# SSM and router stages of a two-layer decoder step: another order of the work, products of the identity in TensorE's queue, and router logits from unscaled data

**Trace summary.** How to read it: one execution, slowest core, us unless ns; L and a number is a source line. 1 busy time by engine, 2 the same in 40 slices (tenths; PEclk the granted TensorE clock), 3 DMA queues, 4 the chain that set the end, 5 groups by cost and what they waited for, 6 DMA issues and landing times.

```text
span 1624.5 us, 23515 instructions
## 1 busy us (share of the span) xinstructions
PE 1505.5 (93%) x8247; PEld 1283.9 (79%) x8248; DVE 1253.0 (77%) x1522; ACT 995.7 (61%) x1299; POOL 120.5 (7%) x142
## 2 busy tenths in 40 slices
PE   2589989999898879999999999998999999999995
PEld 1578989999777868888887888887888888888884
DVE  7844655553557469999987989987989989999993
ACT  3443444433466347777766777766777767777772
POOL 3971103000100000000000000000000000000000
PEclk9589989999999989999999999999999999999997
DMA  2004579555423229999987999987999998999980
GB/s 102 27 1 163 185 131 311 181 182 182 156 78 137 94 93 368 364 369 352 364 320 293 364 361 360 364 318 296 363 367 350 367 341 326 366 364 354 366 326 28
DMA packets 61947, 423.66 MB, mean 261 GB/s; under 512 B 8302, under 2 KB 8454, under 8 KB 11665
## 3 DMA queue, kind: packets, MB, share of 16 engines
q1 hardware_dynamic: 58784, 412.37, 67.1%
q0 software_dynamic: 3056, 9.85, 3.0%
HBM read 415.31 MB, written 6.88 MB: 260 GB/s over the span
## 4 chain that ended last, share of the span: by engine, by line
PE 89%; DVE 7%; ACT 3%; issue 1%; DMA 0%; SPq 0%; DVEq 0%; ACTq 0%
PE ps L1670 26%; PE ps L1672 25%; PE ps L1671 25%; PE ps L1889 2%; PE ps L1902 2%; PE ps L1500 1%; PE ps L1558 1%; PE ps L1589 1%; PE ps L1915 1%; PE ps L1590 1%; PE ps L1536 1%; ACT TM L613 1%; PE ps L1857 0%; DVE rstd L939 0%; DVE AM L1065 0%
## 5 line engine op out<-in xcount | busy, mean ns | idle before, releaser
L1178 DVE TENSOR_TENSOR WL<-raw,WH 128x1024 fp32r<-128x1024 f32 x774 | 906.4, 1222 | 126.9 <-ACT WH L650 126.4
L650 ACT CAST WH<-raw 128x1024 fp32r<-128x1024 f32 x774 | 772.9, 1049 | 181.2 <-PE ps L1672 181.1
L1670 PE MATMUL ps<-WH,XEH 128*128 128x512 f32 x896 | 362.3, 404 | 9.7 <-issue 8.2
L1672 PE MATMUL ps<-WH,XEL 128*128 128x512 f32 x896 | 353.3, 394 | 0.0
L1671 PE MATMUL ps<-WL,XEH 128*128 128x512 f32 x896 | 351.7, 393 | 0.0
L1670 PEld LDWEIGHTS ps<-WH,XEH 128*128 128x128 f32 x896 | 169.5, 189 | 44.8 <-issue 8.6
L1672 PEld LDWEIGHTS ps<-WH,XEL 128*128 128x128 f32 x896 | 169.5, 189 | 42.8
L1671 PEld LDWEIGHTS ps<-WL,XEH 128*128 128x128 f32 x896 | 169.8, 190 | 35.4
L1670 PE MATMUL ps<-WH,AFH 128*128 128x512 f32 x448 | 178.1, 398 | 0.0
L1671 PE MATMUL ps<-WL,AFH 128*128 128x512 f32 x448 | 176.9, 395 | 0.0
L1672 PE MATMUL ps<-WH,AFL 128*128 128x512 f32 x448 | 176.8, 395 | 0.0
(11 more groups left out here) (358 smaller groups left out, 1777.0 us busy)
## 6 DMA issues: line engine op xcount, KB each, us to landing
raw<-in_we SPq DMA_DIRECT2D x336, 1024.0 KB, 5.1
raw<-in_wd SPq DMA_DIRECT2D x51, 1024.0 KB, 4.9
bias_rows<-SC POOLq DMA_DIRECT2D x1, 3072.0 KB, 37.1
BIAS<-bias_rows POOLq DMA_DIRECT2D x16, 128.0 KB, 8.6
U<-in_xu SPq DMA_DIRECT2D x1, 1280.0 KB, 7.7
X<-in_xT SPq DMA_DIRECT2D x1, 1056.0 KB, 10.0
out_yT<-XN SPq DMA_DIRECT2D x2, 528.0 KB, 2.7
out_ks<-KCT POOLq DMA_DIRECT2D x1, 1024.0 KB, 8.3
```

Source lines behind the costliest of these rows:

```text
L650: a.copy(WH[tile[2] % SPLIT][:, cols], raw[slot_][:, cols]).then_inc(sem("hi_made"), 1)
L1178: v.tensor_tensor(WL[tile[2] % SPLIT][:, cols], raw[tile[2] % RING][:, cols], WH[tile[2] % SPLIT][:, cols].bitcast(F32), ALU.subtract).the ...
L1670: t_.matmul(out, sh, mh, start=first, stop=False)
L1672: return t_.matmul(out, sl, mh, start=False, stop=last)
```

**Old kernel.**

- median of 3 runs: 1626.13 us
- the profiled execution: 1626.27 us, span 1624.5 us
- PE, DVE, ACT, POOL busy: 1505.5, 1253.0, 995.7, 120.5 us
- chain that ended last, by engine: PE 89%, DVE 7%, ACT 3%, issue 1%
- granted TensorE clock, mean: 0.959
- HBM: 260 GB/s over the span

**Computes.**

```python
def rmsnorm(x, g):
    xf = x.astype(jnp.float32)
    y = xf * lax.rsqrt(jnp.mean(xf * xf, axis=-1, keepdims=True) + EPS)
    return (y * g.astype(jnp.float32)).astype(x.dtype)
...
def moe_swiglu(h, w_router, w_gu, w_down):
    logits = jnp.einsum('btd,de->bte', h, w_router, preferred_element_type=jnp.float32)
    top_v, top_i = lax.top_k(logits, TOP_K)
    gates = jax.nn.softmax(top_v, axis=-1)
    comb = jnp.einsum('btk,btke->bte', gates, jax.nn.one_hot(top_i, N_EXPERTS, dtype=jnp.float32))
    out = jnp.zeros(h.shape, jnp.float32)
    for e in range(N_EXPERTS):
        out = out + comb[..., e:e + 1] * swiglu(h, w_gu[e], w_down[e]).astype(jnp.float32)
...
def s5_mixer(u, h0, a_re, a_im, log_dt, b_re, b_im, c_re, c_im, d_skip, w_glu):
    ...
    bu = lax.complex(jnp.einsum('btgh,gph->btgp', uf, jnp.real(b_bar)),
                     jnp.einsum('btgh,gph->btgp', uf, jnp.imag(b_bar)))
    ...
    _, h = lax.associative_scan(_ssm_combine, (a, bu), axis=1)
    y = (jnp.einsum('btgp,ghp->btgh', jnp.real(h), c_re) - jnp.einsum('btgp,ghp->btgh', jnp.imag(h), c_im))
    y = y.reshape(bsz, t_len, D_MODEL) + d_skip * u
    z = jax.nn.gelu(y).astype(u.dtype)
    gl = z @ w_glu
    out = gl[..., :D_MODEL] * jax.nn.sigmoid(gl[..., D_MODEL:])
```

**Patch.** In the SSM, VectorE runs turn_back(0, 0) ahead of input_side(1, ...), and scale_u(1) within it; TensorE runs the Toeplitz blocks of the first half two rounds later, the last two behind swap(1, 0), and multiplies the identity by itself at seven places (keep_busy, 36 products in all, into a bank whose content nobody reads then). ScalarE's masks and its Gelu table load move with them. At the router, w_router is multiplied once by the norm's gain; the logits are products of it with the unscaled X, made one chunk at a time in the O projection; they are transposed together with the root of the mean square and divided by it for each token. X, not XN, is transposed for the tokens; the root divides on the way out of PSUM, and the gain multiplies after the gather. XN is no longer made there. The gates are computed behind the dispatch matrices.

```diff
@@ VectorE, SSM
             scale_u(0)
             phases(0)
             phases(1)
-            scale_u(1)
             dve.wait_ge(sem("b_loaded"), 64)
             dve.wait_ge(sem("a_built"), 1)
+            turn_back(0, 0)
             for s in range(L):
                 input_side(1, s)
-                if s % 2:
-                    turn_back(0, s // 2)
+                if s in (1, 3, 5):
+                    turn_back(0, s // 2 + 1)
+                if s == 4:
+                    scale_u(1)
             scan(0)
             turn_back(1, 0)
+            unturned(0)
             states(0)
@@ ScalarE, SSM
                 if j < 3:
                     a_turned(2 * j + 3)
-                masks(j - 1)
-            masks(3)
-            table_ahead(ACT.Gelu_apprx_tanh)
+                if j > 1:
+                    masks(j - 2)
+            masks(2)
...
             v_out(1, 0)
             a_turned(11)
+            masks(3)
...
             v_out(1, 3)
+            table_ahead(ACT.Gelu_apprx_tanh)
@@ TensorE, SSM
+            def keep_busy(n, turned):
+
+                pe.wait_ge(sem("at_ready"), turned)
+                for _ in range(n):
+                    t_.matmul(ps[:, 4, 0:P], ident[:, :], ident[:, :], start=True, stop=True)
...
                 if b < 6:
                     turn_a(0, b + 3)
+                if b == 0:
+                    keep_busy(12, 3)
                 swap(0, b // 2)
-                if b:
-                    toeplitz(0, b - 2)
-                    toeplitz(0, b - 1)
-            toeplitz(0, 6)
-            toeplitz(0, 7)
+                keep_busy((6, 5, 3, 0)[b // 2], (3, 5, 7, 8)[b // 2])
+                if b >= 4:
+                    toeplitz(0, b - 4)
+                    toeplitz(0, b - 3)
+            keep_busy(4, 8)
+            toeplitz(0, 4)
+            toeplitz(0, 5)
+            keep_busy(6, 8)
             turn_a(1, 0)
...
             swap(1, 0)
+            toeplitz(0, 6)
+            toeplitz(0, 7)
             swap_states(0)
@@ TensorE, O projection and router
+            def logit_part(c):
+
+                if c == 0:
+                    pe.wait_ge(sem("router_scaled"), 1)
+                pe.wait_ge(sem("resid_o"), c + 1)
+                mm = t_.matmul(ps[0:E, 5, 0:NT], WR[:, c, :], X[:, c, :], start=(c == 0), stop=(c == KC - 1))
+                if c == KC - 1:
+                    mm.then_inc(sem("raw_logits_made"), 1)
...
                     for c in range(2 * (n - O0) - 2, 2 * (n - O0)):
                         norm_part(3, c)
+                        logit_part(c)
             for c in range(KC - 2, KC):
+                logit_part(c)
                 norm_part(3, c)
-            pe.wait_ge(sem("root_ready"), 4)
-
-            pe.wait_ge(sem("router_loaded"), 16)
-            for k in range(KC):
-                pe.wait_ge(sem("xn_ready"), 2 * KC + k + 1)
-                for t in range(3):
-                    rows = tokens(t)
-                    mm = t_.matmul(ps[0:rows, 3, t * E:(t + 1) * E], XN[:, k, t * P:t * P + rows], WR[:, k, :],
-                                   start=(k == 0 and t == 0), stop=(k == KC - 1), skip_group_check=True)
-            mm.then_inc(sem("logits_made"), 1)
...
+                if t == 0:
+                    pe.wait_ge(sem("lgt_ready"), 1)
+                    pe.wait_ge(sem("root_ready"), 4)
+                    for u in range(3):
+                        n = tokens(u)
+                        t_.transpose(turned_lg[0:n, u, :], LGT[:, u * P:u * P + n], ident[0:E, 0:E])
+                        mm = t_.transpose(turned_root[0:n, u:u + 1], root[0:1, u * P:u * P + n], ident[0:1, 0:1])
+                    mm.then_inc(sem("lg_turned"), 1)
@@ TensorE, expert_gate_up
-                elif experts:
-                    pe.wait_ge(sem("xel_ready"), pe.snap(r * 4 + 4 * experts))
                 slots = slice(half * P, (half + 1) * P)
                 for kq in range(4):
+                    if experts and j == 0 and kq:
+                        pe.wait_ge(sem("xel_ready"), pe.snap(r * 4 + experts * (kq + 1)))
+                    elif experts and j == 0:
+                        pe.wait_ge(sem("xel_ready"), pe.snap(r * 4 + experts * 2))
@@ ScalarE, router
+            act.wait_ge(sem("rtok_ready"), 1)
+            act.wait_ge(sem("ht_cleared"), 2)
...
-                    a.copy(HTH[0:rows, t, hf * 512:hf * 512 + 512], ps[0:rows, HT_BANK[2 * t + hf], :]).then_inc(sem("hth_ready"), 1)
+                    a.activation(HTH[0:rows, t, hf * 512:hf * 512 + 512], ps[0:rows, HT_BANK[2 * t + hf], :], ACT.Copy,
+                                 scale=rtok[0:rows, t:t + 1]).then_inc(sem("hth_ready"), 1)
+            act.wait_ge(sem("gap_ready"), 1)
+            a.activation(r4[:, :, :], r3[:, :, :], ACT.Exp).then_inc(sem("gexp_ready"), 1)
@@ VectorE, router
+            def ht_low(t):
+                rows = tokens(t)
+                for hf in range(2):
+                    half_ = slice(hf * 512, hf * 512 + 512)
+                    dve.wait_ge(sem("hth_ready"), 2 * t + hf + 1)
+                    v.scalar_tensor_tensor(out=HTL[0:rows, t, half_], in0=ps[0:rows, HT_BANK[2 * t + hf], :],
+                                           scalar=rtok[0:rows, t:t + 1], in1=HTH[0:rows, t, half_].bitcast(F32),
+                                           op0=ALU.mult, op1=ALU.subtract).then_inc(sem("ht_ready"), 1)
+
+            ht_low(0)
             dve.wait_ge(sem("pos_made"), 1)
...
             dispatch(zero, 0, 0)
             dispatch(dve.snap(zero + 1), 0, 1)
+            ht_low(1)
+            ht_low(2)
+            dve.wait_ge(sem("gexp_ready"), 1)
+            link(v.tensor_tensor(GATE[:, :, :], r4[:, :, :], SELM[:, :, :], ALU.mult))
...
+            for i in range(4):
+                tokens_lo(zero, i, 2)
             spread_gates(zero, 0)
...
+            lo(dense(NDENSE - 1 + SPLIT))
```

More of the change, by code:

```diff
@@ L60 @@
 RING = 6
-HT_BANK = (1, 2, 5, 6, 7, 0)
+HT_BANK = (1, 2, 3, 6, 7, 0)
 S_BANK = (0, 1, 6)
@@ L185, in build @@
         WR = sb("WR", [P, KC, E])
+        rtok = sb("rtok", [P, 3])
         tri = sb("tri", [P, P])
@@ L281, in build @@
         exps_upto = lambda u: sum(3 if h < NH else 2 for h in UNITS[:u + 1])
+        LGT = XN[0:E, 0, :]
+        turned_lg = ps[:, 4, 0:3 * E].rearrange("p (t e) -> p t e", t=3)
+        turned_root = ps[:, 4, 3 * E:3 * E + 3]
+        POS0 = 4 * E
         loaded = [sem(f"tile_loaded_{i}") for i in range(RING)]
@@ L355, in _ @@
             for k in range(2):
-                sp.wait_ge(sem("xn_ready"), 3 * KC + 4 * (k + 1))
+                sp.wait_ge(sem("xn_ready"), 2 * KC + 4 * (k + 1))
                 sp.dma_start(yT[:, 4 * k:4 * k + 4, :], XN[:, 4 * k:4 * k + 4, :]).then_inc(sem("y_stored"), 16)
@@ L480, in _ @@
             pool.dma_start(WR[:, :, :], wr).then_inc(sem("router_loaded"), 16)
+            pool.wait_ge(sem("router_loaded"), 16)
+            pool.wait_ge(sem("vec_loaded"), 16)
+            g.tensor_tensor(WR[:, :, :], WR[:, :, :], vec[:, G_FFN1, :].unsqueeze(2).to_broadcast([P, KC, E]), ALU.mult)\
+                .then_inc(sem("router_scaled"), 1)
             pool.wait_ge(sem("bias_rows_ready"), 1)
@@ L532, in norm_root @@
                 act.wait_ge(sem("sq_summed"), KC * (i + 1))
-                if i:
+                if i == 4:
+                    act.wait_ge(sem("lg_turned"), 1)
+                elif i:
                     act.wait_ge(sem("rstd_ready"), i)
@@ L862, in tokens_hi @@
                 act.wait_ge(sem("gathered"), act.snap(r * 4 + experts * (i + 1)))
-                a.copy(XEH[:, 2 * i:2 * i + 2, :].rearrange("p c n -> p (c n)"), ps[:, i, :])\
-                    .then_inc(sem("xeh_ready"), experts)
+                for c in (2 * i, 2 * i + 1):
+                    ins = a.activation(XEH[:, c, :], ps[:, i, (c % 2) * 2 * P:(c % 2 + 1) * 2 * P], ACT.Copy,
+                                       scale=vec[:, G_FFN1, c:c + 1])
+                ins.then_inc(sem("xeh_ready"), experts)
             def expert_rest(r, more, next_pair=False):
@@ L939, in norm @@
                 v.reciprocal(rstd[:, :], root[:, :]).then_inc(sem("rstd_ready"), 1)
-                dve.wait_ge(sem("rstd_ready"), i + 1)
+                dve.wait_ge(sem("rstd_ready"), min(i, 3) + 1)
                 if lo_part is None:
@@ L1076, in turn_back @@
                 dve.wait_ge(sem("turn_ready"), 3 * hf + 3)
+                if hf and b == 0:
+                    dve.wait_ge(sem("last_ready"), 1)
                 g8 = slice(8 * b, 8 * b + 8)
@@ L1100, in scan, with unturned @@
                 v.tensor_tensor(GL[:, gs], SV[:, :, NB - 1], wv[:, :, NB - 1], ALU.add).then_inc(sem("last_ready"), 1)
+            def unturned(hf):
+                dve.wait_ge(sem("scanned"), 2 * hf + 2)
                 link(v.tensor_tensor(TB[:, :, :], SV[:, :, :], COS[hf][:, :, :], ALU.mult))
@@ L1156, in _ @@
             scan(1)
+            unturned(1)
             states(1)
@@ L1320, in _ @@
```

(49 more changed lines are left out.)

**Effect.** New time over old: 0.9895, so faster.

The kernel takes 1608.84 us (median of 4 runs, 1607.04 to 1609.79); the kernel before took 1625.9 us in the runs beside it (median of 4). The ratio is 0.9895, with a 95% interval of 0.9878 to 0.9912: 17.1 us less.

The account below looks back on a forecast made before the run. The prediction had TensorE waiting for VectorE and ScalarE in the SSM, logits waiting for the norm, and TensorE bounding the experts. From 1626.1 us it took 9.5 (SSM) and 10.5 (router): 1606 us, range 1597 to 1616.

Parts of the forecast that it names:

- That work leaves VectorE's queue ahead of the first projections: SSM: with turn_back(0, 0) in front, the projection at 66.79 us can start near 60.4; about 9.5 us less for the SSM.
- That the identity products are worth under 1 us: SSM: the 36 identity products fill TensorE's waits and may lift its clock; under 1 us, counted inside the 9.5.
- That the SSM's lead reaches the end: After the SSM: the experts' stretch is TensorE's, 989.30 of 1000 us busy, so an earlier start should carry to the end.
- The router: Entry to the experts: logits leave the wait for the norm, HTL comes earlier, gates later; net about 10.5 us less.
- the logits inside the O projection: O projection: 8 raw products of X, about 0.45 us each, add roughly 3 us to TensorE's queue; selection about 8 us earlier.
- HTL pieces made before the positions and gates put later: Ahead of the gather: HTL, 3.59 us, is partly done while positions are made; GATE and DG go behind the gather's start.
- The gather: Entry to the experts: the gather keeps its 7.54 us.
- The first expert product: Start of the experts: the first product needs two XEL pieces, not four; no separate size given.
- The way to slower that the prediction named: Identity products delay the serial chain 10 us, logits add 3.6, no earlier start reaches the end: about 1640 us; slower 0.02.

**Why the prediction was right, and where its terms were wrong.**

The prediction said 1606 us, in a range of 1597 to 1616, from 9.5 us in the SSM and 10.5 at the entry to the experts; 1608.84 us was measured.

**The main cause.** Two serial stretches got shorter: the SSM, because VectorE's queue no longer kept TensorE waiting and TensorE's pieces ran at the full clock, and the entry to the experts, because the logits left the path behind the norm. The experts, whose pace is TensorE's (883.9 of 900.1 us busy), began 18 us earlier and carried that to the end (17.7 us at the last norm). With the router part alone the kernel took 1619.16 us, with the SSM's new order as well 1613.36, with the identity products too 1608.84, from 1625.61 before.

**That work leaves VectorE's queue ahead of the first projections: right, but mis-sized.** The step was that with the first turn-back in front of the coefficients the second projections can start near 60.4 us, and that the order brings nearly all of the SSM's 9.5 us. They did, at 60.38 us, and at 60.57 us without the identity products. But at the clock of 0.50 the rounds behind them ran slowly, and the order by itself brought 4.0 us at the SSM's last Toeplitz block (155.70 us with the router part alone, 151.73 with the order too) and 5.8 us in the time.

**That the identity products are worth under 1 us: this step failed.** They were taken to fill waits and perhaps lift the clock a little. With the 36 products left out the second half's projections started at 92.96 us and not at 84.50, the last Toeplitz block at 151.73 and not at 142.26, and the kernel took 4.5 us more by the medians. The trace shows how: without them TensorE was granted 0.50 (1.2 GHz) from 56 to 76 us; with them 0.95 and 1.00 (2.4 GHz), and the first three pairs of Toeplitz blocks took 1.80, 1.80 and 2.04 us instead of 2.77, 2.80 and 3.55. The chain through that stretch runs over TensorE's pieces, so their length is time. The Trainium skill, "TensorE: Matmul & The Clock Gate", section "What's actually happening", describes this: the array's clock has a half-rate state which it is in by default, and activity of TensorE releases it; by that rule the trace agrees.

**Why the products pay only with the new order.** Alone in the old order they made the kernel slower, 1630.02 against 1625.61 us. VectorE's coefficients still stood ahead of the first turn-back; TensorE was busy 3.19 of 10 us between 56 and 66 us, and the clock that the products had raised to 0.96 was at 0.53 in the next stretch, where the work was. The order took the wait away, the products kept the clock through what was left of it. That is why the products alone win little in the SSM (1.15 us at its last Toeplitz block). It is not why they lose: in the trace the loss stands in the experts' stretch, 902.3 us against 899.3, and its cause is open.

**That the SSM's lead reaches the end: half right.** At its last Toeplitz block the SSM was 13.8 us ahead, more than the 9.5 forecast. By the scores of the single tokens 9.7 us were left. What took the rest goes with the clock, at two places. Where the GLU begins it was 0.59 and 0.56 for 12 us in the kernel after, and in a kernel with only the first 18 products 0.72 for 6 us and then 1.00; from the last Toeplitz block to the norm behind the GLU the first takes 66.8 us, the second 64.5 and the kernel before 64.6. From the norm behind the dense SwiGLU to the scores the kernel after takes 79.7 us and the kernel before 77.1, with the clock at 0.77 instead of 0.89 in the first 15 us and at 0.66 instead of 0.85 in 10 us later on. The kernel with the first 18 products was 2.2 us behind at the end of the SSM, level at the next norm and 1.8 us ahead at the scores, and took 1608.05 us, no more than with all 36. So the second half of the products brings nothing that the time shows. The same section of the Trainium skill says that the gate's timing does not start anew with the kernel. That would fit a cost which is now 2 us and now none after one and the same wait; no run here shifts the work in time and changes nothing else, so this is argued, not shown.

**The router: right in kind, 8.2 us to the gather and 9.1 to the first expert product, not 10.5.** The term that was mis-sized is the logits inside the O projection. Three microseconds were counted; a logit product took 0.54 us, not 0.45, and a norm product behind one 0.64 instead of 0.45. Eight of one and five of the other make 8 x 0.54 + 5 x 0.19 = 5.3 us, and from the single tokens' scores to the last norm product's end the kernel takes 54.1 us where it took 48.9, 5.2 more. Behind that end the selection of experts followed after 2.0 us where it had taken 11.4, so 9.4 us were won there, and the selection starts 9.4 - 5.2 = 4.2 us earlier. The prediction said 8 us and left open whether its 3 us for the logits were already off; either way their price was 2.2 us too low, more than the 1.4 us that the whole fell short. From the selection to the gather 4.0 us were won (13.2 us before, 9.2 after), by HTL pieces made before the positions and gates put later. The gather, which was to keep its 7.54 us, took 8.13. The first expert product waits for two XEL pieces instead of four, and the way to it from the gather's start was still 0.9 us shorter. The sum is 4.2 + 4.0 + 0.9 = 9.1 us.

**The way to slower that the prediction named.** It wanted the products to delay the serial chain by 10 us, 3.6 us for the logits and no gain carried to the end. It priced a product at 0.27 us at the low clock. The first twelve, most of them at 0.50, took 4.48 us (53.13 to 57.61), or 0.37 each, and all 36 kept TensorE busy for 10.8 us, most of them at the full clock: the total was met only because the price was too low and the clock higher than assumed. They stood mostly in waits. Without the new order the kernel with them was slower by 4.4 us, and the logits cost 5.2. But the experts kept the lead: 900.1 us from the first scatter to the last norm, 899.3 before.

**Luck in the sum.** The SSM won 4.3 us more than forecast and gave 4.1 back, so that 9.7 us against 9.5 is no hit of the reasoning: the order brought less than it was given, the identity products far more, and the losses behind them weren't foreseen. The router brought less than forecast, and the sum was 2.8 us off. The parts don't add up either: alone they brought 6.2 and 6.5 us, together 17.1. In the traces of both single parts the experts' stretch is 2.1 us longer than before (901.4 us each), and in that of the whole change 0.8. What makes that stretch vary wasn't followed.

**What to carry to other kernels.**

Where a serial stretch hands work between engines and TensorE's share of it runs at the low clock, price TensorE's pieces at both levels: products without a use can be worth placing if they bridge to real work, and here were worth nothing where a long wait still followed. Clear the wait first and then fill what is left, and time each group of fillers by itself, since a lead that the trace shows early may be given back at the next wait. Small products put into the queue of the bounding engine cost their full length, and can lengthen the product behind them.

**What the runs showed of the hardware.**

- After the same wait where the GLU begins the granted clock was 0.59 and 0.56 over 12 us in the kernel after, and 0.72 over 6 us and then 1.00 in the one with 18 products.
- TensorE was busy 6.83 of 10 us at a granted clock of 0.50 in one kernel and 6.99 at 0.97 in another, in the same 10 us of the span. The two kernels differ by the first 18 identity products, 12 of them in the wait ahead of 57.6 us.
- A product with 8 columns of weights took 0.54 us for 264 columns of data, more than one with 128 columns of weights (0.45 us), and made the product behind it longer by 0.19 us.
- Granted clock alone doesn't rank kernels: with the identity products alone the mean over the run was 0.959 to 0.964, that of the kernel before 0.956 to 0.963, and the first was slower by 4.4 us.
